# V pages on 128 partitions, turned weights by identity products in column tiles, K ring of 12 and V ring of 6

## The chip, the cores and the metric

The kernel runs on one core of a Trainium2 chip. The metric is the device time of one launch in microseconds. TensorE is called PE, VectorE DVE, ScalarE ACT, GpSimd POOL and SyncE SP, as in the rows of the profile; PEld is PE's loading of weights (the stationary operand).

## The reference, cut to what matters

One layer of a decoder step with two branches, over 1024 prompt tokens and 8 sequences of 8 new tokens. Each of the 8 sequences also has 4096 past tokens in a paged cache of f32 (32 pages of 128 tokens, 8 heads of 64). The change lies in this part alone:

```python
def _fox_sample(q, k_new, v_new, logf_new, cache_k, cache_v, cache_logf, page_table):
    k_past = cache_k[page_table].reshape(Bd, P, H, hd)
    v_past = cache_v[page_table].reshape(Bd, P, H, hd)
    ...
    s_past = jnp.einsum('bqhd,bkhd->bhqk', q, k_past).astype(jnp.float32) * FOX_SCALE
    s_past = s_past + c_q - c_past.transpose(0, 2, 1)[:, :, None, :]
    ...
    p = jax.nn.softmax(jnp.concatenate([s_past, s_new], axis=-1), axis=-1)
    o = (jnp.einsum('bhqk,bkhd->bqhd', p[..., :P].astype(v_past.dtype), v_past)
         + jnp.einsum('bhqk,bkhd->bqhd', p[..., P:].astype(v_new.dtype), v_new))
```

The rest is a projection of all 1088 tokens by a wide weight matrix, causal attention over the prompt, a gated linear attention (GLA) with its state, and a merge with three more matrix products.

## The kernel before, in words

The kernel has three parts one after another: `build_fox` (prompt attention), `build_gla` (projections for the GLA, the GLA, and the attention over the cache), and `build_merge`. The change is in `build_gla` alone. All engines there walk one list, `steps = schedule()`, which is written out once: `decode_steps` names the steps of the cache work with a cost each, `gla_steps` those of the projections and the GLA, and `schedule` merges the two by these costs. Every engine executes the steps that it has a handler for, in that order, and waits on semaphores counted by the other engines. The change touches neither list, so the order of the steps stays.

Projections (`z`, the helper's line L289) are products of f32 split into two parts, three for each of 8 blocks; each is 384 or 320 columns wide.

The cache work goes by sets of 4 pages, 8 sets a sequence, 64 in all. For sequence s and set n:

- SP loads K and V pages with one DMA each of 256 KB (`load_k`, `load_v`), whose place it reads from the page table. `k_page` is a ring of 10 pages with one token on each partition. `v_page` is a ring of two sets of 4 pages; page x of a set lies on partitions 32x to 32x+31, with four blocks of 32 tokens side by side. SP asks for four more K pages when the scores of a set are done (`sstep`), for four more V pages when the products with V of a set are done (`vstep`).
- `kt`: DVE turns K in place in 32 x 32 blocks (L1671), two pages at a time.
- `sc`: PE multiplies `q_row` (32 rows of weights, in one of four column tiles) with two pages at a time, 64 columns a product (L1924). DVE adds the bias that POOL has loaded to `sc` (`prep`), one sequence behind come the maximum, the exponential and so on (`soft`, `exp`).
- `pt`: PE turns the weights of a set, 128 x 128 for each parity e of the heads, by two transposes (L1943) into PSUM; ACT copies them to `p_t`.
- `pv`: PE multiplies `p_t` by V (L1958), 64 columns a product, and sums over all sets of a sequence in `bank[6]`. One set lags: `pt` of set m-1 stands ahead of `pv` of set m-2.
- `pn`, `pnv`: the same for the 8 new tokens (L1968, L1978). `out`, `od`: ACT scales the sums, PE turns them (L1986) and DVE multiplies them into `os_fm`.
- `ql`: once a sequence, PE spreads q by 16 products with 32-column slices of the identity in column tiles (L1904), which ACT copies to `q_row`.

The shape 128\*32 in a row of the profile is a product with 32 columns of weights, hence in a column tile. In f32 one product is two MATMUL instructions in the trace; a transpose is one.

Of the kernel before, what the change touches and what calls it, by code (L numbers as in the profile page):

```python
# [23 lines left out]
P = 128  # L24
D = 1024
SEQ = 1024
NB, TS = 8, 8
NHB = NB // 2
NSAMP = NB * TS
# [1231 lines left out]
def build_gla(block, ins, outs, scratch, gates, sem, sb, psum, bank, cc, vv, epsb, stream, os_fm, q_s, k_s, newb, glr):  # L1261
# [6 lines left out]
    NK, SLOTS = 10, 5  # L1268
    with ExitStack() as ctx:
# [27 lines left out]
        v_page = sb(ctx, "v_page", [P, 2, 4, FW])  # L1297
# [6 lines left out]
        p_t = sb(ctx, "p_t", [P, 2, 2 * P + 24])  # L1304
        pn_t = sb(ctx, "pn_t", [NSAMP + TS, 2, NHP, TS])[NSAMP:NSAMP + TS]
# [20 lines left out]
        v_in_page = [sem(f"v_landed{r}") for r in range(2)]  # L1326
# [66 lines left out]
        def _(sp):  # L1393
# [12 lines left out]
            def load_v(a):  # L1406

                if a < NB * NPG:
                    part, g = slice(a % 4 * 32, a % 4 * 32 + 32), a // 4 % 2
                    sp.dma_start(v_page[part, g], page("cache_v", a).rearrange("o (b i) c -> (o i) b c", b=4)).then_inc(v_in_page[g], 16)  # L1410
# [7 lines left out]
            def vstep(s, g):  # L1418
                a = 4 * (s * SETS + g) + 8
                W(sp, "pv", s, g + 1)  # L1420
                for j in range(4):
                    load_v(a + j)
# [7 lines left out]
            for a in range(8):  # L1430
                load_v(a)
# [3 lines left out]
            for r in range(2):  # L1435
                sp.wait_ge(v_in_page[r], 64 * NB * SETS // 2)
# [61 lines left out]
        def _(act):  # L1498
# [41 lines left out]
            def pn(s):  # L1540
# [3 lines left out]
                copied(pn_t, rows32[:, :, :, 0:TS]).then_inc(lift_act, 1)  # L1544
# [110 lines left out]
        def _(dve):  # L1655
# [65 lines left out]
            def od(s):  # L1721
                wait_lifted(dve, "od", s)
                for half in range(2):
                    src = diag(lift_bank("od", s)[rows[half], 0:], 32, NHP)
# [169 lines left out]
        def _(pe):  # L1894
# [13 lines left out]
            def sstep(s, n):  # L1908
# [8 lines left out]
                for pair in range(2):  # L1917
                    slot = (4 * (s * SETS + n) + 2 * pair) % NK
                    col = n % 2 * P + pair * HD
                    for e in range(2):  # L1920
                        for f in range(2):
                            for hp in range(NHP):
                                b = 4 * hp + 2 * e + f
                                m = MM(bank[4 + e][32 * hp:32 * hp + 32, col:col + HD].rearrange("p (g t) -> p g t", g=2), q_row[:, b, :],  # L1924
                                       k_page[:, slot:slot + 2, 32 * b:32 * b + 32], start=(f == 0), stop=(f == 1))
# [11 lines left out]
            def pstep(s, g):  # L1937
# [3 lines left out]
                for e in range(2):  # L1941
                    c0 = e * 256 + g % 2 * P
                    m = pe.transpose(lift_bank("pt", s, g)[:, e * P:(e + 1) * P], sc[:, (s * SP + g // 2) % SLOTS, c0:c0 + P], cc("ident"))  # L1943
                m.then_inc(lifted, 1)

            def vstep(s, g):
# [4 lines left out]
                pe.wait_ge(v_in_page[g % 2], 64 * ((s * SETS + g) // 2 + 1))  # L1951
                stream.pass_waits(pe)
                for tb in range(4):
                    for e in range(2):
                        for hp in range(NHP):
                            col = e * P + 32 * hp + TS * tb
                            h = 2 * hp + e
                            m = MM(bank[6][32 * hp:32 * hp + 32, e * HD:(e + 1) * HD], p_t[:, g % 2, col:col + 32], v_page[:, g % 2, tb, h * HD:(h + 1) * HD],  # L1958
                                   start=(g == 0 and tb == 0 and e == 0), stop=(g == SETS - 1 and tb == 3 and e == 1), skip_group_check=True)
# [11 lines left out]
            def pnv(s):  # L1971
# [3 lines left out]
                for e in range(2):  # L1975
                    for hp in range(NHP):
                        h = 2 * hp + e
                        m = MM(bank[6][32 * hp:32 * hp + TS, e * HD:(e + 1) * HD], pn_t[:, e, hp, :], vn_raw[:, h * HD:(h + 1) * HD],  # L1978
                               start=False, stop=False, skip_group_check=True)
# [515 lines left out]
```

## Time and profile before

| | us |
|---|---|
| time, median of 3 runs | 1593.81 |
| lowest and highest run | 1592.14, 1604.89 |
| the profiled execution | 1588.89 |
| its span, first to last instruction | 1587.2 |
| PE busy in it | 1447.4 |
| DVE, ACT, POOL busy | 726.3, 565.3, 528.7 |

The span is the device time less what lies around the first and the last instruction. Busy times are unions of the instructions of an engine; they overlap between engines. A single PE instruction's duration includes its way through the array, so what an instruction costs is read from the start of one to the start of the next.

### The profile page before, as it was taken

The page shows a single profiled execution, that of the slowest core. Times are in us where ns is not written, and L with a number is a line of the kernel's source. Part 1 is how long each engine was busy: PE and PEld are TensorE (multiplying, and loading weights), DVE is VectorE, ACT ScalarE, POOL GpSimd, SP SyncE. Part 2 cuts the span into 40 slices and gives each one's busy share as a digit, 9 for nine tenths or more (in the row PEclk, how much of TensorE's full clock was granted, in tenths as well). Part 3 has the DMA queues.
Part 4 walks back from the last instruction along what each step waited for, and adds up shares of the span by engine and source line. Part 5 has one row for each costly group of instructions (what it writes and reads, how often), then busy time and mean ns, then how long its engine had stood idle before and what let it go on. Part 6 is the DMA issues. An engine that isn't in the chain of part 4 may idle for free. (4 is left out here: it accounts for less than half of the span.)

```text
span 1587.2 us, 43486 instructions
## 1 busy us (share of the span) xinstructions
PE 1447.4 (91%) x16281; PEld 1226.6 (77%) x16281; DVE 726.3 (46%) x1578; ACT 565.3 (36%) x1311; POOL 528.7 (33%) x953
## 2 busy tenths in 40 slices
PE   5999898989978897999989999889998899999998
PEld 5878777777767876788877888768876798888876
DVE  4344353543636555655546545655554223333221
ACT  6343444444532334323443334423334353111100
POOL 4444434440047135344353534454251122111000
PEclk9989999999989999999999999989999999999999
DMA  5131301222238688899997999879985764321521
GB/s 173 32 85 34 85 24 54 72 58 68 55 114 212 189 233 216 225 238 235 239 248 206 263 244 243 219 217 244 231 198 158 224 249 139 108 101 62 167 92 60
DMA packets 153411, 250.51 MB, mean 158 GB/s; under 512 B 45897, under 2 KB 58826, under 8 KB 152690
## 3 DMA queue, kind: packets, MB, share of 16 engines
q1 hardware_dynamic: 121618, 215.68, 49.8%
q0 software_dynamic: 31584, 32.04, 7.3%
q8 instruction: 131, 2.15, 0.6%
q14 instruction: 78, 0.64, 0.1%
HBM read 217.37 MB, written 30.22 MB: 156 GB/s over the span
## 5 line engine op out<-in xcount | busy, mean ns | idle before, releaser
L289 PE MATMUL psum<-h_hi,w_hi 128*128 128x384 f32 (+1 forms) x1344 | 491.0, 365 | 13.8 <-DVE q_fm L915 3.5
L289 PE MATMUL psum<-h_hi,w_lo 128*128 128x384 f32 (+1 forms) x1344 | 446.9, 332 | 0.0
L289 PE MATMUL psum<-h_lo,w_hi 128*128 128x384 f32 (+1 forms) x1344 | 446.4, 332 | 0.0
L1457 POOL DMA_DIRECT2D sc<-tmp_bias x512 | 278.3, 549 | 256.7 <-PE psum L1943 252.6
L289 PEld LDWEIGHTS psum<-h_hi,w_hi 128*128 128x128 f32 x1344 | 258.3, 192 | 67.1 <-issue 48.0
L289 PEld LDWEIGHTS psum<-h_lo,w_hi 128*128 128x128 f32 x1344 | 259.4, 193 | 2.7 <-issue 0.5
L289 PEld LDWEIGHTS psum<-h_hi,w_lo 128*128 128x128 f32 x1344 | 257.9, 192 | 0.0
L678 POOL DMA_DIRECT2D lfp<-in_cache_logf x256 | 124.1, 485 | 176.1 <-issue 176.1
L1671 DVE STREAM_TRANSPOSE k_page<-k_page 128x1024 f32<-128x1024 f32 x128 | 156.1, 1232 | 28.8 <-DMA k_page<-in_cache_k 27.8
L264 DVE TENSOR_TENSOR w_lo<-w_raw,w_hi 128x1024 fp32r<-128x1024 f32 x63 | 76.8, 1219 | 110.6 <-ACT w_hi L259 110.5
L259 ACT ACTIVATE w_hi<-w_raw 128x1024 fp32r<-128x1024 f32 x63 | 66.1, 1049 | 69.3 <-DMA w_raw<-in_w_tiles 37.9
L1958 PE MATMUL psum<-v_page,p_t 128*32 128x64 f32 x4096 | 75.2, 227 | 9.8 <-issue 9.6
L1958 PEld LDWEIGHTS psum<-v_page,p_t 128*32 128x32 f32 x4096 | 63.9, 114 | 24.3 <-issue 23.9
L1924 PEld LDWEIGHTS psum<-k_page,q_row 128*32 128x32 f32 x4096 | 64.8, 116 | 22.6 <-issue 22.2
L1924 PE MATMUL psum<-k_page,q_row 128*32 128x64 f32 x4096 | 75.5, 229 | 5.5 <-issue 5.4
L2376 PE MATMUL psum<-o_hi,w_hi 128*128 128x384 f32 (+1 forms) x192 | 69.1, 360 | 0.0
L2368 PE MATMUL psum<-fox_o,up_a 128*128 128x384 f32 (+1 forms) x192 | 62.5, 468 | 0.4 <-issue 0.4
L2376 PE MATMUL psum<-o_hi,w_lo 128*128 128x384 f32 (+1 forms) x192 | 62.6, 326 | 0.0
L2376 PE MATMUL psum<-o_lo,w_hi 128*128 128x384 f32 (+1 forms) x192 | 62.6, 326 | 0.0
L813 ACT ACTIVATE prob<-prob,nmin 128x128 f32<-128x128 f32 (+7 forms) x64 | 49.5, 773 | 36.1 <-DVE nmin L955 36.1
L2291 ACT ACTIVATE h_hi<-g_pair 128x384 fp32r<-128x384 f32 (+1 forms) x24 | 12.1, 505 | 133.2 <-DVE g_pair L2325 133.2
L124 ACT ACTIVATE sig<-sig 128x384 f32<-128x384 f32 (+1 forms) x54 | 27.2, 504 | 90.2 <-DVE sig L130 90.2
(259 smaller groups left out, 2142.4 us busy)
## 6 DMA issues: line engine op xcount, KB each, us to landing
k_page<-in_cache_k SPq DMA_DIRECT2D x256, 256.0 KB, 3.8
v_page<-in_cache_v SPq DMA_DIRECT2D x256, 256.0 KB, 4.9
w_raw<-in_w_tiles SPq DMA_DIRECT2D x63, 512.0 KB, 5.6
g_pair<-tmp_gates SPq DMA_DIRECT2D x16, 544.0 KB, 4.6
sc<-tmp_bias POOLq DMA_DIRECT2D x512, 16.0 KB, 4.4
tmp_ogla<-gate POOLq DMA_DIRECT2D x4, 1088.0 KB, 6.8
g_pair<-tmp_ogla SPq DMA_DIRECT2D x8, 544.0 KB, 7.3
x_in<-in_x_prompt SPq DMA_DIRECT2D x8, 512.0 KB, 6.1
```

The costliest lines, as they stand in the source:

```text
L124: inc(act.activation(g, g, ACT.Exp), "g_sig")
L259: act.activation(self.hi[:, k % 2], self.raw[:], ACT.Copy).then_inc(self.hi_set, 1)
L264: dve.tensor_tensor(self.lo[:, k % 2], self.raw[:], self.hi[:, k % 2].bitcast(F32), ALU.subtract).then_inc(self.lo_set, 1)
L289: m = pe.matmul(out, wt[:, s, k, :], h[:, k, t0:t0 + w], start=(k == 0 and a == 0), stop=(k == KT_ - 1 and a == 2))
L678: pool.dma_start(lfp[a % P:a % P + 1, a // P, :], ins["cache_logf"][ds(page, 1)] .rearrange("o p h -> o (p h)")).then_inc(lf_in[a // P], 16)
L813: inc(act.activation(p, p, ACT.Exp, bias=nmin[:, t % 2, hh:hh + 1], scale=-1.0, accum_out=den[:, t % 2, hh:hh + 1]), "exp_set")
L1457: pool.dma_start(dst, src.unsqueeze(0).to_broadcast([TS, 2, 256])).then_inc(sc_in[j % SLOTS], 16)
L1671: inc(dve.transpose(both, both), "kt_set")
L1924: m = MM(bank[4 + e][32 * hp:32 * hp + 32, col:col + HD].rearrange("p (g t) -> p g t", g=2), q_row[:, b, :], k_page[:, slot:slot + 2, 32 * ...
L1958: m = MM(bank[6][32 * hp:32 * hp + 32, e * HD:(e + 1) * HD], p_t[:, g % 2, col:col + 32], v_page[:, g % 2, tb, h * HD:(h + 1) * HD], start ...
L2368: m = pe.matmul(bank[2 + c][:, 0:w], up_a[:, j % 2, k, :], fox_o[:, k, t0:t0 + w], start=(k == 0), stop=(k == NA - 1))
L2376: m = pe.matmul(bank[5 + c][:, 0:w], wt[:, s, k, :], v[:, k, t0:t0 + w], start=(k == 0 and a == 0), stop=(k == NBR - 1 and a == 2))
```

## The change

V pages get the layout of K pages: one token on each of 128 partitions, in a ring of 6 pages. The K ring grows to 12. The weights are no longer turned by two transposes a set, but by 32 products: for page x of the set, parity e and token block tb, a 32-column slice of `sc` is the stationary operand, a selection of 32 identity columns the moving one, and the result falls on partitions 32 tb to 32 tb+31. So the 128 tokens of one page stand on 128 partitions. Scores are computed for four pages at once (128 columns), products with V for the two heads of a pair at once (128 columns, of which `out` and `od` use the half that belongs to each head).

```diff
-    NK, SLOTS = 10, 5
+    NK, NV, SLOTS = 12, 6, 5
...
-        v_page = sb(ctx, "v_page", [P, 2, 4, FW])
+        v_page = sb(ctx, "v_page", [P, NV, FW])
...
-                    part, g = slice(a % 4 * 32, a % 4 * 32 + 32), a // 4 % 2
-                    sp.dma_start(v_page[part, g], page("cache_v", a).rearrange("o (b i) c -> (o i) b c", b=4)).then_inc(v_in_page[g], 16)
+                    slot = a % NV
+                    sp.dma_start(v_page[:, slot, :], page("cache_v", a).rearrange("o p c -> (o p) c")).then_inc(v_in_page[slot // 2], 16)
...
-                a = 4 * (s * SETS + g) + 8
+                a = 4 * (s * SETS + g) + NV
...
-                    src = diag(lift_bank("od", s)[rows[half], 0:], 32, NHP)
+                    src = diag(lift_bank("od", s)[rows[half], half * TS:], 32, NHP)
...
-                for pair in range(2):
-                    slot = (4 * (s * SETS + n) + 2 * pair) % NK
-                    col = n % 2 * P + pair * HD
-                    for e in range(2):
-                        for f in range(2):
-                            for hp in range(NHP):
-                                b = 4 * hp + 2 * e + f
-                                m = MM(bank[4 + e][32 * hp:32 * hp + 32, col:col + HD].rearrange("p (g t) -> p g t", g=2), q_row[:, b, :],
-                                       k_page[:, slot:slot + 2, 32 * b:32 * b + 32], start=(f == 0), stop=(f == 1))
+                slot, col = 4 * (s * SETS + n) % NK, n % 2 * P
+                for e in range(2):
+                    for f in range(2):
+                        for hp in range(NHP):
+                            b = 4 * hp + 2 * e + f
+                            m = MM(bank[4 + e][32 * hp:32 * hp + 32, col:col + P].rearrange("p (g t) -> p g t", g=4), q_row[:, b, :],
+                                   k_page[:, slot:slot + 4, 32 * b:32 * b + 32], start=(f == 0), stop=(f == 1))
...
-                for e in range(2):
-                    c0 = e * 256 + g % 2 * P
-                    m = pe.transpose(lift_bank("pt", s, g)[:, e * P:(e + 1) * P], sc[:, (s * SP + g // 2) % SLOTS, c0:c0 + P], cc("ident"))
+                picks = cc("ident").rearrange("p (h b q) -> p b h q", h=NHP, q=TS)
+                for x in range(4):
+                    for e in range(2):
+                        c0 = e * 256 + g % 2 * P + 32 * x
+                        for tb in range(4):
+                            dst = lift_bank("pt", s, g)[32 * tb:32 * tb + 32, x * HD:(x + 1) * HD].rearrange("p (h e q) -> p e h q", e=2, q=TS)
+                            m = MM(dst[:, e], sc[:, (s * SP + g // 2) % SLOTS, c0:c0 + 32], picks[:, tb], start=True, stop=True)
...
-                pe.wait_ge(v_in_page[g % 2], 64 * ((s * SETS + g) // 2 + 1))
+                for pair in range(2 * (s * SETS + g), 2 * (s * SETS + g) + 2):
+                    pe.wait_ge(v_in_page[pair % (NV // 2)], 32 * (pair // (NV // 2) + 1))
...
-                for tb in range(4):
-                    for e in range(2):
-                        for hp in range(NHP):
-                            col = e * P + 32 * hp + TS * tb
-                            h = 2 * hp + e
-                            m = MM(bank[6][32 * hp:32 * hp + 32, e * HD:(e + 1) * HD], p_t[:, g % 2, col:col + 32], v_page[:, g % 2, tb, h * HD:(h + 1) * HD],
-                                   start=(g == 0 and tb == 0 and e == 0), stop=(g == SETS - 1 and tb == 3 and e == 1), skip_group_check=True)
+                for x in range(4):
+                    slot = (4 * (s * SETS + g) + x) % NV
+                    for hp in range(NHP):
+                        col = HD * x + 2 * TS * hp
+                        m = MM(bank[6][32 * hp:32 * hp + 32, 0:P], p_t[:, g % 2, col:col + 32], v_page[:, slot, hp * P:(hp + 1) * P],
+                               start=(g == 0 and x == 0), stop=(g == SETS - 1 and x == 3))
...
-                for e in range(2):
-                    for hp in range(NHP):
-                        h = 2 * hp + e
-                        m = MM(bank[6][32 * hp:32 * hp + TS, e * HD:(e + 1) * HD], pn_t[:, e, hp, :], vn_raw[:, h * HD:(h + 1) * HD],
-                               start=False, stop=False, skip_group_check=True)
+                for hp in range(NHP):
+                    m = MM(bank[6][32 * hp:32 * hp + 2 * TS, 0:P], pn_t[:, hp].rearrange("p e q -> p (e q)"), vn_raw[:, hp * P:(hp + 1) * P],
+                           start=False, stop=False, skip_group_check=True)
```

`p_t` ends with 16 columns more than are written instead of 24, and `pn_t` keeps its pairs in another order, to which ACT's copy is adapted.

## Rows read from the trace of the kernel before

**Rows 1.** The page, part 1: busy us (share of the span) xinstructions of each engine

```profile
PE 1447.4 (91%) x16281; PEld 1226.6 (77%) x16281; DVE 726.3 (46%) x1578; ACT 565.3 (36%) x1311; POOL 528.7 (33%) x953
```

**Rows 2.** Windows: length, busy us (instructions) of PE, PEld, DVE, ACT, POOL; clock, DMA share, GB/s

```profile
440.00:1275.00 835.00, 756.14 (x12162) 638.40 (x12161) 442.74 (x968) 305.54 (x799) 341.55 (x629) 0.96 0.84 219
480.00:550.00 70.00, 59.30 (x950) 54.42 (x948) 41.72 (x71) 16.68 (x43) 25.91 (x48) 0.93 0.70 199
```

**Rows 3.** Lines of PE: group, count | busy us, mean ns | idle before it, releasers

```profile
L1958 PE MATMUL psum<-v_page,p_t 128*32 128x64 f32 x4096 | 75.2, 227 | 9.8 <-issue 9.6
...
L1943 PE MATMUL psum<-con,sc 128*128 128x128 f32 x128 | 25.9, 284 | 1.9 <-issue 1.9
```

**Rows 4.** Timeline of PE: start us, us, engine, line, op, tiles, shape, count

```profile
701.03 0.38 PE L1943 MATMUL psum<-con,sc 128*128 128x128 f32 x2
701.17 0.39 PE L289 MATMUL psum<-h_hi,w_hi 128*128 128x320 f32 x1
701.40 0.30 PE L289 MATMUL psum<-h_lo,w_hi 128*128 128x320 f32 x1
701.54 0.31 PE L289 MATMUL psum<-h_hi,w_lo 128*128 128x320 f32 x1
...
701.98 0.31 PE L289 MATMUL psum<-h_hi,w_lo 128*128 128x320 f32 x1
702.21 1.10 PE L1958 MATMUL psum<-v_page,p_t 128*32 128x64 f32 x64
703.25 0.44 PE L289 MATMUL psum<-h_hi,w_hi 128*128 128x384 f32 x1
703.52 0.34 PE L289 MATMUL psum<-h_lo,w_hi 128*128 128x384 f32 x1
703.70 0.34 PE L289 MATMUL psum<-h_hi,w_lo 128*128 128x384 f32 x1
```

**Rows 5.** Timeline of PE at five places with column-tiled bursts

```profile
584.11 0.38 PE L1943 MATMUL psum<-con,sc 128*128 128x128 f32 x2
584.42 1.10 PE L1958 MATMUL psum<-v_page,p_t 128*32 128x64 f32 x64
...
722.97 0.46 PE L1904 MATMUL psum<-q_s,con 128*32 128x32 f32 x32
723.25 0.66 PE L1958 MATMUL psum<-v_page,p_t 128*32 128x64 f32 x30
...
853.82 1.07 PE L2073 MATMUL psum<-s,q_sp 128*32 128x256 f32 x16
854.82 0.44 PE L1943 MATMUL psum<-con,sc 128*128 128x128 f32 x2
...
1106.24 0.46 PE L1904 MATMUL psum<-q_s,con 128*32 128x32 f32 x32
1106.63 0.44 PE L289 MATMUL psum<-h_hi,w_hi 128*128 128x384 f32 x1
...
1224.27 0.55 PE L1943 MATMUL psum<-con,sc 128*128 128x128 f32 x2 [1.57 <-issue]
```

**Rows 6.** Tile views of k_page (first) and v_page: engine op, count, durations, first and last start; landing

```profile
DMA to landing us min/median/max: 2.5/3.8/10.3
...
L1958 PE MATMUL psum<-v_page,p_t x4096: 216/219/317, 550.4 to 1265.8; 128*32 128x64 f32 x196
DMA to landing us min/median/max: 2.9/4.9/10.5
```

**Rows 7.** Timeline of SyncE's queue, then of PE, near the end of the stretch

```profile
1238.07 4.15 SPq L1410 DMA_DIRECT2D v_page<-in_cache_v  x4
...
1235.50 1.10 PE L1958 MATMUL psum<-v_page,p_t 128*32 128x64 f32 x64
1241.90 1.10 PE L1958 MATMUL psum<-v_page,p_t 128*32 128x64 f32 x64
```

**Rows 8.** Waits of VectorE, 480 to 550 us: us in total, times, longest

```profile
DVE k_page L1671 <- DMA k_page<-in_cache_k: 19.6, 8, 8.0
```

More of the change, by code:

```diff
@@ L1303, in build_gla @@
         sc_new = sb(ctx, "sc_new", [P, 2, 2, TS + SP])
-        p_t = sb(ctx, "p_t", [P, 2, 2 * P + 24])
-        pn_t = sb(ctx, "pn_t", [NSAMP + TS, 2, NHP, TS])[NSAMP:NSAMP + TS]
+        p_t = sb(ctx, "p_t", [P, 2, 2 * P + 16])
+        pn_t = sb(ctx, "pn_t", [NSAMP + TS, NHP, 2, TS])[NSAMP:NSAMP + TS]
         u_t = cc("bdones")
@@ L1325, in build_gla @@
         k_in_page = [sem(f"k_landed{r}") for r in range(NK // 2)]
-        v_in_page = [sem(f"v_landed{r}") for r in range(2)]
+        v_in_page = [sem(f"v_landed{r}") for r in range(NV // 2)]
         sc_in = [sem(f"sc_in{r}") for r in range(SLOTS)]
@@ L1429, in _ @@
                 load_k(a)
-            for a in range(8):
+            for a in range(NV):
                 load_v(a)
@@ L1434, in _ @@
                 sp.wait_ge(k_in_page[r], 32 * len(range(r, NB * NPG // 2, NK // 2)))
-            for r in range(2):
-                sp.wait_ge(v_in_page[r], 64 * NB * SETS // 2)
+            for r in range(NV // 2):
+                sp.wait_ge(v_in_page[r], 32 * len(range(r, NB * NPG // 2, NV // 2)))
         @block.gpsimd
@@ L1543, in pn @@
                 rows32 = lift_bank("pn", s)[0:TS, 0:2 * P].rearrange("p (e h c) -> p e h c", e=2, h=NHP)
-                copied(pn_t, rows32[:, :, :, 0:TS]).then_inc(lift_act, 1)
+                copied(pn_t.rearrange("p h e q -> p e h q"), rows32[:, :, :, 0:TS]).then_inc(lift_act, 1)
             def out(s):
```

## The prediction

> **What bounds the kernel now.** I read the page first: TensorE (PE) is busy in 91% of the span, and no other engine passes half [rows 1]. The stretch that the change touches, 440 to 1275 us (found from the first and last starts of its instructions), then has PE busy for 756.14 of 835.00 us, so 78.9 us idle, at a granted clock of 0.96, with the DMA engines at 0.84 [rows 2]. All cache work runs here, between the projections. Two resources are therefore near full, and I looked at which one PE actually waits for. The timeline of PE shows projections, turns and products packed without idle [rows 4]: an instruction added there is paid in full. By contrast the products of V (L1958) sat idle before them for only 9.8 us in 64 bursts, nearly all "issue", the turns (L1943) for 1.9 us [rows 3]. V's landings are thus mostly hidden, and so are K's except at the start of the stretch [rows 8]. I price the change on PE first, then look at what the rings do.
>
> **Turned weights: from 2 transposes to 32 products a set.** 128 transposes are 64 sets of 2 [rows 3]. Among projections a pair takes 0.14 us from its first start (701.03) to the next instruction's (701.17), and the projection after it is followed after 0.23 instead of 0.14 us, so 0.09 more: 0.23 us together [rows 4]. The new code issues 32 products of 32 columns in 128*32 tiles. Such a shape exists: the turn of q (L1904) is 16 products, which the trace counts as 32 instructions of 32 columns, two for each f32 product. When another column-tiled burst follows, 32 of them take 0.28 us (722.97 to 723.25), 8.75 ns each; when a projection follows, 0.39 us (1106.24 to 1106.63), so leaving the tiled mode costs 0.11 [rows 5]. 32 products are 64 instructions: 0.56, I take 0.55 us because the first few of a burst are the slow ones. Entering the mode shows as 0.23 instead of 0.14 us before the burst at 702.21, 0.09; after the burst the first projection needs 0.27 instead of 0.18 us, 0.09 [rows 4]. New cost: 0.55 + 0.11 + 0.09 + 0.09 = 0.84 us against 0.23, so +0.61 us where the turn stands alone. In 24 of the 64 sets a column-tiled burst follows at once (counted on the timeline, the first at 584.11, the last at 1224.27). There the old pair takes 0.31 us to the burst's start [rows 5], and the new one 0.09 + 0.55 = 0.64 without another change of mode: +0.33. Sum: 40 x 0.61 + 24 x 0.33 = 32.3 us. A granted clock of 0.96 is 8% of the time at half speed, where the burst takes twice as long: +2.6. Together **+35 us**. Bounds of the burst: in the products of 256 columns an instruction takes (1.00 - 0.11)/16 = 0.0556 us (853.82 to 854.82) [rows 5], so 32 columns by their columns alone would be 7 ns, 0.45 us a burst: -7 us in all. If the strided result and the cut identity make it 10 ns: +6 us.
>
> **Products of 128 columns.** K's and V's products go from 64 to 32 instructions a set, each of twice the columns. If the number of instructions set the time this would halve two bursts. The rows speak for columns: V's burst takes 1.04 us to the next instruction (702.21 to 703.25), less 0.11 for the mode 0.93, so 14.5 ns for 64 columns, against 8.75 for 32 and 55.6 for 256 [rows 4, 5]. 128 columns lie between 27.8 (half of 256) and 29.0 (twice 64) ns, 0.89 to 0.93 us for 32 of them. I take 0.91: 0.02 us x 128 bursts = **-2.6 us**, with bounds 0 and -5.
>
> The rule that stands closest is of the Trainium skill, TensorEngine Tiling (Array Packing), section Instruction Overhead: a product of one column takes as long as one of about 60, some 60 cycles. Taken for each instruction of a burst, an estimate by it is 25 ns at 2.4 GHz, 1.6 us for a turn. The rows give 8.75 ns when four column tiles alternate, so for the burst as a whole the trace does not agree; what the rule would make of the time stands beside the last rival.
>
> **K ring of 12.** Pages are now asked for three sets ahead instead of two and a half. VectorE waited 19.6 us for K between 480 and 550 [rows 8], and PE was idle for 10.7 of those 70 us, for all reasons together [rows 2]. Only some of PE's part hangs on K, through VectorE's queue, and a VectorE that waits 19.6 of 70 us is held by the pace of the pages more than by how early they are asked for. Gain 0 to 11 us; I take **-3**.
>
> **V ring of 6, on 128 partitions.** Before, both sets of a ring of 8 pages: a page is asked for two sets ahead. Now only half of the next set is there; its other two pages are asked for when the products of this set are done, and the products of the next wait for all four at once. V's 64 bursts start from 550.4 to 1265 us [rows 6, 7], 11.3 us apart on average. Where the timeline shows it, SyncE issues the first page 1.5 us after the burst has ended and the next 1.3 us later (four in 4.15 us) [rows 7]; with the median landing of 4.9 us [rows 6] the second is there 2.8 + 4.9 = 7.7 us after the end. 11.3 - 1.04 - 7.7 leaves a cover of 2.6 us, to which the slower turn adds 0.6. At the end, with no K left, it isn't covered: bursts start at 1235.50 and 1241.90, 6.4 us apart, while SyncE issues from 1238.07 on [rows 7]. The second page, issued at about 1239.4 and landing after 4 to 5 us, is 1.5 to 2.5 us late. Five or six such boundaries, the last two the closest, less 0.6 each for the turn, give **+6 us**, bounds 0 and 20. Does writing 128 partitions in place of 32 help? K does that already and lands after 3.8 against 4.9 us [rows 6], but K also has the empty start of the stretch to itself, so I grant nothing of it in the sum and keep it inside the bounds. Queued behind PE's wait are projections, and nothing overtakes them.
>
> **Absorbed.** 64 bursts spread over the stretch also lie between a VectorE or ScalarE step and PE's wait for it; the 78.9 us idle shrink a little: **-4** (0 to -12). The rest costs nothing: ScalarE copies the same 256 columns, sums in PSUM and the mask steps keep their size, the new tokens' products go from 16 to 8 small instructions, and SyncE issues as many DMAs. PE's instructions stay nearly the same in number (4096 fewer, 3968 more), so what "issue" costs I leave as it is, +-6.
>
> Sum against the profiled execution: 35 - 2.6 - 3 + 6 - 4 = +31 us on 1588.9 (its span of 1587.2 and 1.7 around it), 1620. The median of the runs is 4.9 us above the profiled one: **1625 us**.
>
> **Rivals.**
> (a) Faster: bursts go by instructions. Then 128 products' bursts fall by half of 0.93, 59 us, against +35: 24 us less, **1570**. It decides once a 128-column instruction takes under 21 ns. Against it stand three sizes that grow with the columns [rows 5]. Chance 0.05.
> (b) No change. PE is idle for 78.9 us, VectorE waits for K, and the DMA engines are 0.84 busy [rows 2, 8]: if K's ring and V's landings on all partitions take away 11 us of waits, V's ring costs nothing, and absorption takes its 12, 35 - 2.6 - 11 - 12 = +9 remains: **1603**. Against it: most idle stretches belong to the VectorE and ScalarE chain, which the change leaves alone. Chance 0.15.
> (c) The V ring becomes the bound. If landings go from 4.9 to 9.2 us (the maximum seen is 10.5 [rows 6]), the second page is there 1.04 + 2.8 + 9.2 = 13.0 us after the last burst's start, where 11.3 + 0.6 are given: 1.1 us late, at some 30 of the 56 inner boundaries: +30, **1655**. It decides from a landing of 8.1 us. For it: DMA engines at 0.84. Against it: a slower PE spreads the same bytes. Chance 0.13.
> (d) The tiles of the turn don't overlap, since four products in a row load the same slice of sc. An untiled 128-column transpose takes 0.07 us [rows 4], 32 columns 0.0175, 64 of them 1.12 us: +0.57 x 64 = 36 more, **1661**. The turn of q, the same shape, overlaps. Chance 0.04.
> By the Trainium skill's page named above, 1.6 us a turn would add 67 us to the forecast, an estimate of 1692.
>
> **How the numbers follow.** The forecast has 0.63. It and (b), (c) reach from the low corner, where most small gains come together, to (c): range **1603 to 1655**, (a) and (d) left out. About 1% is what a measurement of this kernel can tell. Slower by over 1% (above 1609.7): the forecast nearly whole, (c), (d), 0.79; within 1%: most of (b) and a little of the forecast, 0.15; faster 0.06, from (a) and an edge of (b).
>
> **What would show it.** The turn's group should show 4096 instructions of 32 columns, and one burst 0.65 to 0.70 us from its first start to a projection's. K's and V's bursts should stay at 1.0 us with 32 instructions. VectorE's wait for K should fall in 480 to 550. Idle before V's products should grow after 1200 and not before. The merge after 1275 keeps its length. I am wrong if K's or V's bursts are clearly shorter than 0.9 us, if the turn's is near the old pair, or if V's products wait in the middle of the stretch.

## The result and the profile after

The change makes the kernel a little slower. The median went from 1594.47 to 1615.38 us, a ratio of 1.0116 with a 95% interval of 1.006 to 1.0171. That it is slower is clear of noise; whether by over 1% is not. The profiled execution took 1612.76 us where that of before took 1588.89, so the two traces are 23.9 us apart. Nearly all of it, 23.1 us, lies in the stretch with the cache work: from the first turn of q to the last turn of the output (L1986) it takes 833.5 us (457.6 to 1291.2) instead of 810.4 (461.8 to 1272.2). What lies ahead of it is 4 us shorter and what lies behind 5 us longer, both in code that the change doesn't touch (behind, one wait for y_tok is 7.5 instead of 3.9 us).

The stretch in the windows view, which answers to [rows 2] (length, busy us and instructions of PE, PEld, DVE, ACT, POOL, then granted clock, DMA share, GB/s); below it 700 to 1100 us:

```profile
440.00:1300.00 860.00, 783.07 (x11988) 645.68 (x11988) 441.68 (x967) 307.70 (x800) 342.79 (x629) 0.97 0.70 212
```
```profile
700.00:1100.00 400.00, 376.46 (x5991) 310.81 (x5986) 221.34 (x480) 150.59 (x394) 178.96 (x328) 1.00 0.77 232
```

The same 400 us of before:

```profile
700.00:1100.00 400.00, 378.58 (x6247) 321.02 (x6246) 221.99 (x483) 150.55 (x396) 178.47 (x328) 0.96 0.92 236
```

PE is idle for 76.9 us (860.00 - 783.07) where it was idle for 78.9. (The two windows differ in length as the stretches do.) The clock is at 0.97 over the stretch instead of 0.96. From 700 to 1100 it fell once, to 0.91 between 820 and 840, where in the kernel before seven of the twenty windows of 20 us are below 1.00. The DMA engines are busy for 0.77 of those 400 us instead of 0.92, at nearly the same rate (232 and 236 GB/s).

The groups of PE that answer to [rows 3] (count | busy us, mean ns | idle before it), the scores' group added:

```profile
L1960 PE MATMUL psum<-v_page,p_t 128*32 128x128 f32 x2048 | 71.9, 281 | 5.6 <-DMA v_page<-in_cache_v 3.7 <-issue 1.2 <-ACT p_t L1506 0.4
L1922 PE MATMUL psum<-k_page,q_row 128*32 128x128 f32 x2048 | 71.7, 282 | 8.0 <-issue 7.9
...
L1945 PE MATMUL psum<-con,sc 128*32 128x32 f32 x4096 | 50.2, 201 | 2.5 <-issue 2.4
```

The turn went from 128 instructions and 25.9 us busy to 4096 and 50.2. The products have 2048 instructions instead of 4096, and in front of V's products "issue" fell from 9.6 to 1.2 us, while 3.7 us of waits for V's DMA are new.

PE's timeline at one turn, one V burst, and a turn with a burst directly behind it, to be held against [rows 4, 5]:

```profile
709.39 0.34 PE L289 MATMUL psum<-h_hi,w_lo 128*128 128x384 f32 x1
709.66 0.76 PE L1945 MATMUL psum<-con,sc 128*32 128x32 f32 x64
710.35 0.44 PE L289 MATMUL psum<-h_hi,w_hi 128*128 128x384 f32 x1
710.63 0.34 PE L289 MATMUL psum<-h_lo,w_hi 128*128 128x384 f32 x1
710.81 0.34 PE L289 MATMUL psum<-h_hi,w_lo 128*128 128x384 f32 x1
...
711.61 1.08 PE L1960 MATMUL psum<-v_page,p_t 128*32 128x128 f32 x32
712.62 0.44 PE L289 MATMUL psum<-h_hi,w_hi 128*128 128x384 f32 x1
```
```profile
717.56 0.76 PE L1945 MATMUL psum<-con,sc 128*32 128x32 f32 x64
718.17 1.08 PE L1922 MATMUL psum<-k_page,q_row 128*32 128x128 f32 x32
```

A turn takes 0.69 us to the projection behind it (709.66 to 710.35), enters after 0.27 and is followed after 0.28 us, and takes 0.61 us when a burst follows (717.56 to 718.17). V's burst of 32 wide instructions takes 1.01 us where 64 narrow ones took 1.04.

The tile views of k_page and v_page, against [rows 6]: DMA from issue to landing.

```profile
DMA to landing us min/median/max: 2.6/3.4/7.8
```
```profile
DMA to landing us min/median/max: 2.5/3.4/6.7
```

### The profile page after: what moved, and what is told of

Same layout as the page of the kernel before. It is cut to its first block and busy times, and to the rows that moved or that the text cites. A ratio compares the mean times of both kernels' runs of the same rounds, so it can differ in the third digit from the quotient of the medians.

```text
span 1611.1 us, 43160 instructions
## 1 busy us (share of the span) xinstructions
PE 1469.2 (91%) x16089; PEld 1228.3 (76%) x16089; DVE 726.4 (45%) x1578; ACT 567.6 (35%) x1311; POOL 530.6 (33%) x953
## 5 line engine op out<-in xcount | busy, mean ns | idle before, releaser
L289 PE MATMUL psum<-h_hi,w_hi 128*128 128x384 f32 (+1 forms) x1344 | 489.5, 364 | 13.8 <-DVE q_fm L915 3.5
L289 PE MATMUL psum<-h_hi,w_lo 128*128 128x384 f32 (+1 forms) x1344 | 445.2, 331 | 0.0
L289 PE MATMUL psum<-h_lo,w_hi 128*128 128x384 f32 (+1 forms) x1344 | 444.8, 331 | 0.0
L289 PEld LDWEIGHTS psum<-h_hi,w_hi 128*128 128x128 f32 x1344 | 256.8, 191 | 79.3 <-issue 67.8
L289 PEld LDWEIGHTS psum<-h_lo,w_hi 128*128 128x128 f32 x1344 | 258.1, 192 | 2.5 <-issue 0.2
L289 PEld LDWEIGHTS psum<-h_hi,w_lo 128*128 128x128 f32 x1344 | 256.9, 191 | 0.0
L1922 PE MATMUL psum<-k_page,q_row 128*32 128x128 f32 x2048 | 71.7, 282 | 8.0 <-issue 7.9
L1960 PE MATMUL psum<-v_page,p_t 128*32 128x128 f32 x2048 | 71.9, 281 | 5.6 <-DMA v_page<-in_cache_v 3.7
L1922 PEld LDWEIGHTS psum<-k_page,q_row 128*32 128x32 f32 x2048 | 54.1, 112 | 24.4 <-issue 23.7
L2376 PE MATMUL psum<-o_hi,w_hi 128*128 128x384 f32 (+1 forms) x192 | 69.1, 360 | 0.0
L1960 PEld LDWEIGHTS psum<-v_page,p_t 128*32 128x32 f32 x2048 | 54.8, 111 | 17.0 <-issue 15.7
L1506 ACT ACTIVATE p_t<-psum 128x256 f32<-128x256 f32 x64 | 24.3, 380 | 120.5 <-PE psum L1945 120.2
```

The lines of the kernel that those rows point to most:

```text
L289: m = pe.matmul(out, wt[:, s, k, :], h[:, k, t0:t0 + w], start=(k == 0 and a == 0), stop=(k == KT_ - 1 and a == 2))
L1922: m = MM(bank[4 + e][32 * hp:32 * hp + 32, col:col + P].rearrange("p (g t) -> p g t", g=4), q_row[:, b, :], k_page[:, slot:slot + 4, 32 * ...
L1960: m = MM(bank[6][32 * hp:32 * hp + 32, 0:P], p_t[:, g % 2, col:col + 32], v_page[:, slot, hp * P:(hp + 1) * P], start=(g == 0 and x == 0), ...
L2376: m = pe.matmul(bank[5 + c][:, 0:w], wt[:, s, k, :], v[:, k, t0:t0 + w], start=(k == 0 and a == 0), stop=(k == NBR - 1 and a == 2))
```

## The experiments

Each is the kernel of before or of after with one part edited. Ratios are to the kernel before run beside it, with medians of 1593.74 to 1596.38 us, and are given with 95% intervals. "Issue idle" below is the sum of what the lines view puts down to issue in front of three groups: scores, turn, V's products. It is 16.9 us before (5.4, 1.9 and 9.6) and 11.5 us after.

The table takes each profiled execution from the first turn of q to the last turn of the output. "Packet stops" is the part of PE's idle that ends where a new packet of instructions begins, with the number of such stops; how they are found stands under the turn alone. "Clock" is what the granted clock took, one less the clock, summed over windows of 4 us. "Rest" is the length less idle and clock: the work at full speed.

| us | length | PE idle | packet stops | clock | rest |
|---|---|---|---|---|---|
| before | 810.4 | 69.1 | 7.8 (4) | 29.8 | 711.5 |
| after | 833.6 | 67.8 | 1.7 (2) | 21.9 | 743.9 |
| the turn alone | 893.9 | 105.8 | 41.1 (22) | 39.3 | 748.8 |
| half of the turn | 847.1 | 81.9 | 18.2 (12) | 29.9 | 735.3 |
| the turn, with V on 128 | 862.0 | 87.3 | 23.3 (17) | 25.3 | 749.5 |
| V's DMA alone | 802.9 | 69.0 | 0.4 (1) | 23.6 | 710.3 |
| V's pages in another order | 804.7 | 68.1 | 6.3 (4) | 23.4 | 713.2 |
| all but the turn | 799.0 | 68.8 | 0 | 21.4 | 708.8 |
| all but the wide products | 867.7 | 84.7 | 24.9 (18) | 33.8 | 749.2 |
| wide products, old layout | 839.4 | 95.8 | 0 | 38.5 | 705.0 |
| K ring of 8 | 839.1 | 94.0 | 4.8 (5) | 31.6 | 713.5 |
| rings of 8 and 8 | 838.3 | 72.1 | 0.5 (1) | 21.8 | 744.5 |
| order and wide V products | 809.4 | 71.3 | 0 | 28.1 | 710.0 |

One execution a kernel was profiled. That of before, 1588.89 us, is 5.6 us under the median of its runs, and those of single experiments lie up to 8.5 us off theirs, so gains read from the table can differ by some us from those of the medians.

### The turn alone

```diff
-                for e in range(2):
-                    c0 = e * 256 + g % 2 * P
-                    m = pe.transpose(lift_bank("pt", s, g)[:, e * P:(e + 1) * P], sc[:, ..., c0:c0 + P], cc("ident"))
+                for e in range(2):
+                    for r in range(4):
+                        for x in range(4):
+                            c0 = e * 256 + g % 2 * P + 32 * x
+                            m = MM(lift_bank("pt", s, g)[32 * x:32 * x + 32, e * P + 32 * r:e * P + 32 * r + 32],
+                                   sc[:, ..., c0:c0 + 32], cc("ident")[:, 32 * r:32 * r + 32], start=True, stop=True)
```

> The kernel before with one edit: the two 128x128 transposes of a set are made as 32 products of 32 columns in column tiles (16 groups of four), with the same result in the same place. Layout of V, rings and the widths of the other products stay. Theory A (the turn is paid in full on PE, and the rest of the change gives some back): 40 turns at +0.61 and 24 at +0.33 us, with the share at half speed, +33 to +36 us, ratio 1.021 to 1.023; one burst 0.69 us from its first start to a projection's. Theory B (the turn itself costs only what the whole change costs, because idle PE time and a steadier clock absorb it): +18 to +24 us, ratio 1.012 to 1.015. Theory C (the tiles overlap differently with other slices): a burst off 0.69 us by over 0.1.

Measured: 1668.87 us, ratio 1.0443 (1.0393 to 1.0493). Neither theory had it: it costs 70 us, twice the price by bursts. The burst itself is as priced. Its lines in the lines view of PE:

```profile
L1961 PE MATMUL psum<-v_page,p_t 128*32 128x64 f32 x4096 | 77.5, 223 | 27.8 <-issue 27.5
L1924 PE MATMUL psum<-k_page,q_row 128*32 128x64 f32 x4096 | 75.7, 228 | 13.1 <-issue 13.0
...
L1945 PE MATMUL psum<-con,sc 128*32 128x32 f32 x4096 | 50.7, 202 | 5.1 <-issue 5.1
```

Issue idle is 45.6 us (27.5 + 13.0 + 5.1) against 16.9. Many of these waits stand in the middle of a burst, where no semaphore is waited for. PE's timeline of this kernel near 933 us, and of the kernel before near 812 us:

```profile
929.30 0.76 PE L1945 MATMUL psum<-con,sc 128*32 128x32 f32 x64
929.91 0.53 PE L1961 MATMUL psum<-v_page,p_t 128*32 128x64 f32 x20
933.81 1.49 PE L1961 MATMUL psum<-v_page,p_t 128*32 128x64 f32 x44 [3.37 <-issue]
```
```profile
811.76 0.46 PE L1904 MATMUL psum<-q_s,con 128*32 128x32 f32 x32
812.03 0.77 PE L1958 MATMUL psum<-v_page,p_t 128*32 128x64 f32 x39
815.58 0.91 PE L1958 MATMUL psum<-v_page,p_t 128*32 128x64 f32 x25 [2.78 <-issue]
816.42 0.69 PE L289 MATMUL psum<-h_hi,w_hi 128*128 128x384 f32 x1
```

In the turn alone, V's burst directly behind the turn breaks off after 20 of 64 instructions and stands for 3.37 us. Before, V's burst follows the turn of q directly, breaks off after 39 of 64 instructions, stands for 2.78 us and goes on at half the pace: the granted clock had fallen with the idle. The windows around it:

```profile
812.50:814.80 2.30, 0.30 (x22) 0.15 (x11) 1.08 (x7) 1.96 (x9) 2.18 (x4) 1.00 1.03 279
814.80:821.60 6.80, 6.02 (x42) 5.75 (x42) 0.44 (x2) 6.41 (x26) 6.80 (x14) 0.50 0.70 212
```

0.50 is the lower of the clock's two levels, 1.2 instead of 2.4 GHz, and it held for 6.8 us. PE has run out of instructions. The page counts packets of 16 KB that bring instructions (queue, packets, MB, share), here of before, of after and of the turn alone:

```profile
q8 instruction: 131, 2.15, 0.6%
```
```profile
q8 instruction: 130, 2.13, 0.6%
```
```profile
q8 instruction: 162, 2.65, 0.7%
```

These packets are PE's alone: its recorded instructions, weight loads and semaphore steps included, are 33569 before, 33241 after and 41505 in the turn alone, and a 256th of each is 131.1, 129.8 and 162.1. After has as many packets as before, since the narrow products that went away paid for the turn. The turn alone has 31 more.

So each 256 instructions of PE need a new packet, and the trace has both times. In the turn alone PE passes 127 such places in the stretch. At 22 of them it stands for over 0.3 us, 41.1 us in all, and each of the 22 stops comes at the same count, a multiple of 256 instructions from the others; in each, the packet that brings what follows had landed 1.24 to 1.64 us before PE went on. At the places without a stop it had landed at least 1.2 us before PE came there. The stop at 933.81 goes with the packet that was under way from 931.08 to 932.38, the only one that starts in 931.0 to 931.2:

```profile
q8 instruction: 1, 0.02, 40.6%
```

Before there are 4 such stops, 7.8 us, all in V's products, among them that of 2.78 us above; after there are 2, 1.7 us. What else all of PE's groups in the stretch put down to issue is 24 to 30 us in every kernel of the table. Against before the turn alone is 83.5 us longer in the trace: 37.3 of work, 36.7 of idle (33.3 of it at packets) and 9.5 of clock. The next two runs vary the number of instructions and the load of the DMA engines that bring them.

### Half of the turn

```diff
-                for e in range(2):
+                m = pe.transpose(lift_bank("pt", s, g)[:, 0:P], sc[:, ..., g % 2 * P:g % 2 * P + P], cc("ident"))
+                for e in range(1, 2):
                     for r in range(4):
```

> The kernel before with the turn of one parity by a transpose and that of the other by 16 products of 32 columns in column tiles, same result: half of the step that cost 72 us by itself in this layout, 2048 more PE instructions. Theory A (idle put down to issue grows steeply only once dense bursts follow each other, so it is not in proportion): the burst itself costs 64 x 0.45 us, 28 us, and issue 0 to 6 us more: ratio 1.017 to 1.022. Theory B (in proportion to the number of instructions): half of 72, or 28 plus 17: ratio 1.026 to 1.030.

Measured: 1623.66 us, ratio 1.0174 (1.0146 to 1.0202), so +28 us, within theory A. But issue idle of 17.3 us in the groups of scores, turn and V's products hides part of it: some stops now stand before projections (L289, 8.0 us, the longest 5.3). Counted at the packets there are 12 stops of 18.2 us, 10.4 more than before. The first 2048 instructions thus cost 10 us in stops and the second 2048 another 23, 28 and some 42 us of time.

### The turn alone, with V on 128 partitions

```diff
-                    part, g = slice(a % 4 * 32, a % 4 * 32 + 32), a // 4 % 2
-                    sp.dma_start(v_page[part, g], page("cache_v", a).rearrange("o (b i) c -> (o i) b c", b=4)).then_inc(v_in_page[g], 16)
+                    g = a // 4 % 2
+                    sp.dma_start(v_page[:, g, a % 4], page("cache_v", a).rearrange("o p c -> (o p) c")).then_inc(v_in_page[g], 16)
```

> The kernel before with both the turn by 32 products and V's DMA onto 128 partitions; the products with V still read the old places, so values are paired with the wrong weights in the attention over the cache for the new tokens. Some 16000 PE instructions in the stretch as with the turn alone (1.0443), DMA as light as in the changed kernel. Theory A (a late supply of instructions grows with the DMA engines' load): idle put down to issue falls from 59 to 35 to 45 us, and the time to a ratio of 1.020 to 1.028. Theory B (the supply depends on the instructions alone): issue stays at 55 to 60 us, ratio 1.032 to 1.037, which is the turn alone less the 0.0116 that the layout gave without it.

Measured: 1639.63 us, ratio 1.0291 (1.0257 to 1.0325), between the two theories. With the same instructions as the turn alone, issue idle falls from 45.6 to 28.7 us:

```profile
L1924 PE MATMUL psum<-k_page,q_row 128*32 128x64 f32 x4096 | 76.2, 229 | 10.0 <-issue 9.9
L1961 PE MATMUL psum<-v_page,p_t 128*32 128x64 f32 x4096 | 74.5, 221 | 14.9 <-issue 14.7
```

The two kernels execute the same work (748.8 and 749.5 us in the table); with the lighter DMA packet stops fall from 41.1 to 23.3 us and the clock's loss from 39.3 to 25.3. So the wait depends on both: how many instructions come densely, and how busy the DMA engines are that bring them.

### V's DMA alone

The same edit of `load_v`, in the kernel before with its transposes.

> The kernel before with V's DMA alone changed: each page is written to 128 partitions, one token on each, in a ring of eight pages. The products still read the old places, so values are paired with the wrong weights in the attention over the cache for the new tokens. Theory A (V's landing is hidden): landing falls from 4.9 to about 3.4 us and the DMA engines' share in the stretch from 0.84 to 0.72, and the time stays within 0.4% of before. Theory B (the DMA load feeds back on PE through late K pages, weights and instructions): idle PE time falls by 5 to 10 us, ratio 0.993 to 0.996.

Measured: 1576.69 us, ratio 0.9884 (0.9832 to 0.9935), -18 us: more than theory B gave, though the interval reaches its range. In front of V's products nothing is left of the 9.6 us of issue idle (0.4); the windows of 700 to 1100, and the landing:

```profile
L1958 PE MATMUL psum<-v_page,p_t 128*32 128x64 f32 x4096 | 72.1, 223 | 0.4 <-issue 0.4
```
```profile
700.00:1100.00 400.00, 376.99 (x6392) 320.34 (x6392) 228.81 (x497) 153.78 (x401) 182.84 (x336) 0.99 0.78 241
```
```profile
DMA to landing us min/median/max: 2.5/3.3/6.5
```

The clock over 700 to 1100 is 0.99 instead of 0.96. The DMA engines' share is 0.78 instead of 0.92, for the same pages.

How this becomes time is shown only in part. Theory B's less idle PE did not come: over the stretch PE is idle for 69.0 us where it was for 69.1. Packet stops fell from 7.8 to 0.4 us, but PE's waits for VectorE grew by as much (for o_n from 14.7 to 19.0, for con from 4.9 to 8.0). The 7.5 us that the stretch is shorter are mostly clock, 23.6 instead of 29.8. Another 5.4 us lie ahead of and behind it, in code that this edit doesn't touch, and the rest of the 18 is not in the traces, which are 12.9 us apart. VectorE's wait for K fell as well, from 27.8 to 20.3 us; what that is worth was not separated.

### V's pages in another order

```diff
-                for j in range(4):
+                for j in (0, 2, 1, 3):
                     load_v(a + j)
```

> The kernel before with the four V pages of a set asked for in the order 0, 2, 1, 3, so that pages in flight together lie on partitions of the lower and the upper half by turns. Theory A (V's packets are slow because few write paths serve 32 partitions, and neighbours in flight share them): V's landing falls from 4.9 to 4.3 us or less, the mean of the 2 KB packets from 127 to 118 ns or less, time 0.993 to 0.997. Theory B (each page alone is limited by its 32 partitions, or the order plays no part): landing and packets within 3%, ratio 0.998 to 1.002.

Measured: 1586.66 us, ratio 0.9945 (0.9915 to 0.9974). Landing fell to 4.4 us, DMA share in 700 to 1100 to 0.90, issue idle to 15.0 us:

```profile
DMA to landing us min/median/max: 2.8/4.4/9.2
```

The ratio is in theory A's range and the direction its own, but the sizes fall short: landing 4.4 us where it asked 4.3 or less, and the 2 KB packets of the stretch 121 ns on average where it asked 118, from 127. So how much is due to shared write paths stays open. This version is faster than both kernels. The Trainium skill, SBUF — State Buffer, section "Can I just issue two DMAs to hit both halves?", says that two transfers can't be fused to reach all ports; the measured 0.5% shows that the order of transfers to the two halves is still worth something.

### All of the change but the turn

The changed kernel with the two transposes of before.

> The changed kernel with the turn put back to two transposes a set. V lies on 128 partitions in another order than these transposed weights have, so the attention over the cache for the new tokens is computed from mismatched weights and values; work, sizes and waits are otherwise those of the changed kernel. Theory A: everything but the turn is worth -10 us or so against before (products -2.6, less idle at the start -4, less time at half speed -8, V waits +4): ratio to before 0.990 to 0.997. Theory B: the rest is worth nothing, ratio 0.998 to 1.004, and the turn costs 20. In both the waits for V near the end grow by 0.6 us each, since the turn no longer covers them.

Measured: 1578.69 us, ratio 0.9882 (0.9836 to 0.9928): better than theory A said. The turn in its own kernel therefore costs 1.0116 - 0.9882 = 2.3%, 37 us. In the table 35.1 of them are work (743.9 less 708.8) and 1 is idle. The ratio is also that of V's DMA alone (0.9884): beside the old turn, wide products and other rings add nothing that can be measured.

### All of the change but the wide products

```diff
-                    for hp in range(NHP):
-                        col = HD * x + 2 * TS * hp
-                        m = MM(bank[6][32 * hp:32 * hp + 32, 0:P], p_t[:, g % 2, col:col + 32], v_page[:, slot, hp * P:(hp + 1) * P], ...)
+                    for e in range(2):
+                        for hp in range(NHP):
+                            col, h = HD * x + 2 * TS * hp, 2 * hp + e
+                            m = MM(bank[6][32 * hp:32 * hp + 32, e * HD:(e + 1) * HD], p_t[:, g % 2, col:col + 32], v_page[:, slot, h * HD:(h + 1) * HD], ...)
```

and the scores by pairs of pages as before.

> The changed kernel with the products of K and of V put back to 64 columns, twice as many of them, in the new layout. Theory A (columns set the time): 0.02 us a burst, 128 bursts, +2.6 us against the changed kernel, ratio to before about 1.013 to 1.015. Theory B (dense bursts of short instructions run PE out of instructions): idle put down to issue in front of or inside V's products comes back (9.6 us before, 1.2 in the changed kernel), each with a stretch at half speed behind it: +8 to +14 us against the changed kernel, ratio 1.017 to 1.021.

Measured: 1635.5 us, ratio 1.0231 (1.0176 to 1.0285), 20 us above the changed kernel (18 by the ratios): theory B's direction, and more than the 14 us that it allowed. Issue idle is 31.6 us instead of 11.5, and packet stops 24.9 instead of 1.7:

```profile
L1963 PE MATMUL psum<-v_page,p_t 128*32 128x64 f32 x4096 | 76.7, 223 | 19.6 <-issue 15.9 <-DMA v_page<-in_cache_v 3.0
L1924 PE MATMUL psum<-k_page,q_row 128*32 128x64 f32 x4096 | 75.3, 227 | 12.1 <-issue 12.0
...
L1947 PE MATMUL psum<-con,sc 128*32 128x32 f32 x4096 | 49.3, 199 | 3.7 <-issue 3.7
```

### Wide products in the old layout, and its control

Both have a K ring of 8, since a product over four pages wants four neighbouring slots. ACT's copy orders p_t by pair, block, parity and row; products and the rest are as in the changed kernel. The control is the kernel before with `NK = 8` and nothing else.

```diff
-                copied(p_t[:, g % 2, 0:2 * P], lift_bank("pt", s, g)[:, 0:2 * P]).then_inc(lift_act, 1)
+                copied(p_t[:, g % 2, 0:2 * P].rearrange("p (x e q) -> p e x q", e=2, q=TS),
+                       lift_bank("pt", s, g)[:, 0:2 * P].rearrange("p (e x q) -> p e x q", e=2, q=TS)).then_inc(lift_act, 1)
```

> The kernel before with V on 32 partitions a page and the two transposes kept, but all cache products 128 columns wide: scores over four pages at once (K ring 8, since four slots must be neighbours), products with V for two heads at once (ACT writes p_t in the order pair, block, parity, row). 4096 fewer PE instructions in the stretch, about 7900 instead of 12035, and DMA as slow as before. Theory A (idle put down to issue is a late supply of instructions, so it follows their number): issue idle falls from 25 to 15 to 18 us, time at half speed from 60 to about 45 us, products -2.6 us: ratio 0.986 to 0.992. Theory B (only the DMA engines' load matters, the number of instructions doesn't): products alone, and a K ring of 8 that costs a little: ratio 0.998 to 1.004.

> The kernel before with a K ring of 8 instead of 10 pages, as a control for the two others with such a ring. Theory A: K is late in the first sequence only (VectorE's wait 28 us before, now 32 to 40), +2 to +5 us, ratio 1.001 to 1.004. Theory B: the depth of K's ring matters all along the stretch, +8 us or more.

Measured: 1606.7 us, 1.0069 (1.0039 to 1.01), and 1611.89 us, 1.0097 (1.0064 to 1.013). The wide products missed both their theories. The control shows why: a K ring of 8 costs 15 to 18 us, not 2 to 5, which is its theory B, that the depth matters all along. VectorE's wait for K in the control (waits view: us in total, times, longest), and one of PE's waits that hang on it:

```profile
DVE k_page L1671 <- DMA k_page<-in_cache_k: 85.1, 37, 7.2
```
```profile
PE psum L2005 <- DVE k_in L1781: 10.9, 5, 3.6
```

It is 85.1 us against 27.8, all along the stretch, and VectorE's other steps stand behind it. Against the control the wide products gain 5 us and no more, and the two intervals overlap. 4096 fewer instructions than before bring issue idle from 16.9 only to 12.5 us; no packet stop is left in it, so what is left has other causes than their number.

### Rings of 8 and 8 in the changed kernel

```diff
-    NK, NV, SLOTS = 12, 6, 5
+    NK, NV, SLOTS = 8, 8, 5
```

> The changed kernel with rings of 8 pages for K and 8 for V. Theory A (the rings matter only at their ends): PE's waits for V's DMA, 3.7 us near the end, go away, and VectorE's waits for K between 480 and 550 return (5 us in the changed kernel, 28 before), with gv_tok's wait of some 4 us on PE: within 4 us of the changed kernel, ratio to before 1.010 to 1.014. Theory B (late V pages cost more than the profile puts down to them): 8 us or more under the changed kernel.

Measured: 1617.17 us, ratio 1.0138 (1.0103 to 1.0174), 2 us from the changed kernel by the medians (3.5 by the ratios), and theory A. VectorE waits 51.3 us for K and PE no longer for V. The same ring of 8 that cost 15 us with V on 32 partitions costs next to nothing here, beside a V ring of 8 and with pages that land in 3.3 us: PE is idle for 72.1 us of the stretch, against 94.0 there.

### The order with wide V products

The order 0, 2, 1, 3 and V's products 128 wide, K ring 10.

> The kernel before with V pages asked for in the order 0, 2, 1, 3 (0.9945 by itself) and V's products made 128 columns wide for two heads at once, K ring still 10: 2048 fewer PE instructions. Theory A (fewer and wider products help by 0.02 us a burst and a little idle put down to issue): 2 to 6 us below the order alone, ratio 0.990 to 0.994. Theory B (ScalarE's reordered copy into p_t or nothing): ratio 0.994 to 0.997.

Measured: 1587.25 us, ratio 0.9943 (0.992 to 0.9967), the same as the order alone (0.9945). That is nearer to theory B, but the interval covers part of theory A's range too. The last packet stops went (6.3 us to none), yet PE is idle for 71.3 us instead of 68.1, as its waits for VectorE grew: below the number of instructions that the kernel before has, fewer of them brought nothing that can be measured here.

## Why the prediction was right, and where its terms were not

The runs can be laid in a row, each with one more part of the change: the turn alone +70 us (1.0443), with V on 128 partitions +46 (1.0291), with rings of 12 and 6 and V's products in page order +37 (1.0231, whose interval overlaps with the one before), with wide products +18 (1.0116). The forecast of +31 had the sign and came within 11 us of the 21 measured. Part of that is luck: terms that were far off have opposite signs. Rival (b), no change, had +9 us, which the interval (1.006 to 1.0171, so +10 to +27 us) just leaves out. Its mechanism is real in part: the lighter DMA is worth more than I gave it, and the waits for K and for packets went away, but others took their place, so that PE's idle fell by 1.3 us and not by 23. Its part that V's ring costs nothing nearly held.

**The turn, +35.** By its bursts it was right. With 0.69 to the projection, 0.10 each for entering and leaving and 24 bursts behind it, the trace gives 40 x 0.66 + 24 x 0.40 = 36 us at full speed, and taking the turn out of the changed kernel gives 37, or 35.1 of work in the table. The tiles overlap, so rival (d) is out, and so is the Trainium skill's 60 cycles for each instruction of a burst (TensorEngine Tiling, Instruction Overhead): 64 take 0.61 us here, 9.5 ns each. But 37 us is its price beside the wide products. Alone it costs 70.

**The products, -2.6.** The time of a burst fell by 0.02 to 0.03 us as priced, and rival (a) is out: columns set it. Their worth was mis-sized all the same, 20 us in the changed kernel. The step that failed is the sentence that PE's instructions stay nearly the same in number, so that what "issue" costs is left at +-6. The total was right: issue idle in the changed kernel is 5.4 us less than before. It is the sum of two edits, +3968 and -4096, and neither could be priced without the other: 4096 more cost 17 us beyond their own time in the new layout (20 less the 2.6 of the products) and 34 in the old one (70 less 36); 4096 fewer than before gave 5 us at most.

**V on 128 partitions, 0.** This is the term that failed most. I granted it nothing, since landings were hidden from PE. They were; -18 us came by another way. The DMA engines' share fell from 0.92 to 0.78 in 700 to 1100, packet stops from 7.8 to 0.4 us and the clock's loss from 29.8 to 23.6, while PE's total idle stayed. With the turn in it the same edit took 17.8 us of packet stops and 14.0 of clock away. Why the medians show 18 us where the stretch shows 7.5 is open in part. [rows 3] had the sign of it: 9.6 us before V's products put down to issue, in bursts whose V pages had landed; 7.8 of them are packet stops. [rows 6] had the other: K, the same bytes, landed 1.1 us earlier, which I put down to the empty start. The Trainium skill, SBUF — State Buffer, section Door 1: The DMA port swizzle, states that a transfer to partitions 0 to 31 reaches 8 of 16 ports. The runs agree in kind (0.92 to 0.78, 4.9 to 3.3 us); no run here counts ports.

**K ring, -3, V ring, +6.** V's waits are there, at the end only, 3.7 us instead of 6; rival (c) is out. VectorE's wait for K fell from 27.8 to 5.2 us, to 20.3 by V's layout alone. Rings of 8 and 8 give 1617.17 us, so the two nearly cancel. How much K's 12 alone gives wasn't tried. That 10 to 8 costs 15 us in the old layout says that K's depth was worth more than I took there.

**Absorption, -4, and the clock, +2.6.** Idle fell by 2 us (1.3 in the table). The clock went the other way than priced: it took 29.8 us before and 21.9 after, so -7.9 instead of +2.6. With +32.4 of work (36 for the turn, -3 for the products) and -1.3 of idle this gives the +23.2 of the stretch. Seen so, what parts the forecast from the traces most is the clock, 10.5 us; the turn's work, 35.1 us where 32.3 were priced, made up for some of it. V's DMA alone has 6.2 of the 7.9. That the idle came out as summed (-3 + 6 - 4 = -1) is luck: packet stops fell by 6.1 us, which I had at nothing, and PE's wait for gv_tok by 4.1, while V's DMA brought 3.7 and the waits for VectorE's o_n and con another 6.9.

What I said would show it: the turn's burst of 0.65 to 0.70 us, 4096 instructions, bursts of 1.0 us, less waiting for K early and waits for V after 1200 and not before are all there; what lies behind the stretch grew by 5 us, most of it the one wait for y_tok. What would have shown the mistake isn't in that list: DMA share and clock between 700 and 1100, and PE's stops at packets.

## What to carry to other kernels

Price an edit not only by what PE executes but by how many instructions it must be given in a row, and add up the whole kernel: a burst that is cheap by its columns cost twice its time once PE ran dry. Where idle inside a burst has no semaphore and is put down to issue, see whether it ends at a fixed count of PE's instructions and behind an instruction packet, and look at the DMA engines' share; a lighter transfer can pay there although nobody waits for its data. Load onto all 128 partitions, or at least send neighbouring transfers to different halves.

## What the runs showed of the hardware that I had not expected

- The same 256 KB page to 32 partitions, as four rows of 2 KB each, or to 128 partitions: 4.9 against 3.3 us from issue to landing, and 0.92 against 0.78 of the DMA engines' time over the same 400 us. The order of the four pages alone, 0, 2, 1, 3, is worth 0.5% of the kernel.
- PE can run out of instructions. Idle put down to issue in front of three groups was 8 to 17 us for up to 14000 PE instructions in the stretch, and 46 us for 16000, or 29 to 32 us for 16000 with the lighter DMA. In the turn alone 41.1 us of idle end at a count of 256 instructions, 1.24 to 1.64 us after the packet for the next ones has landed; what else stands as issue stays at 24 to 30 us in all thirteen kernels. Why PE goes on over a microsecond after the landing, no run shows. The Trainium skill, Runtime: NRT & Kernel Launch, section Instruction fetch mechanics, says that fetching is hidden behind the pace of issue; these 41.1 us of the turn alone speak against it where short products follow each other at 8 to 14 ns.
- After an idle of 2.78 us the granted clock stayed at 0.50 for 6.8 us, so that the idle cost its length again in projections at half speed.
